# Last tile of the last stage in two column halves, its ScalarE tables loaded ahead, and gain rows awaited where used

## The edit

Three things change in `combine_and_embed`. VectorE no longer waits for the three rows together: it awaits the row of the first norm before its first use there, and the other two ahead of the loop over the gates. The eighth tile leaves the loop: its gate is biased, passed through the sigmoid, multiplied and squared in two halves of 512 columns, the first as soon as TensorE has finished the first half; VectorE adds the two sums of squares; GpSimd adds the first half into `x`, VectorE the second, and each is stored by itself. ScalarE runs a Sigmoid on one column with no use of its result before the tile, and a Sqrt in the same way after the second half's sigmoid.

```diff
--- before.py
+++ after.py
@@ -1652,7 +1652,10 @@
         def sb(name, shape):
             return ctx.enter_context(nc.sbuf_tensor(name, shape, F32))
 
+        post_g_loaded = sem("late_post_g_loaded")
         gains_loaded = sem("late_gains_loaded")
+        half_squared = sem("last_half_squared")
+        half_out = sem("last_half_out")
         choices_loaded = [sem(f"choices_loaded{b}") for b in range(2)]
         first_ready = sem("first_ready")
         y_ready = sem("y_ready")
@@ -1684,6 +1687,9 @@
         eps = m.eps[:, :]
 
         ys, gs = m.stat[:, 0:T], m.stat[:, T:2 * T]
+        last_squares, unused = m.stat[:, 2 * T:2 * T + 2], m.stat[:, 2 * T + 2:2 * T + 3]
+        halves = (slice(0, D // 2), slice(D // 2, D))
+        L = T - 1
 
         def pair(b):
 
@@ -1700,21 +1706,28 @@
                 sp.dma_start(choices[:, t % 2, :, :].rearrange("p k d -> p (k d)"), y_t[:, t, :]
                              ).then_inc(choices_loaded[t % 2], 16)
                 if t == 0:
-                    sp.dma_start(post_g[:, :], on_all(ffn_post_g)).then_inc(gains_loaded, 16)
+                    sp.dma_start(post_g[:, :], on_all(ffn_post_g)).then_inc(post_g_loaded, 16)
                     sp.dma_start(gate_b[:, :], on_all(b_ple_gate)).then_inc(gains_loaded, 16)
                     sp.dma_start(norm_g[:, :], on_all(ple_norm_g)).then_inc(gains_loaded, 16)
-            for t in range(T):
+            for t in range(L):
                 sp.wait_ge(out_ready, t + 1)
                 sp.dma_start(out_t[:, t, :], m.x_sb[:, t, :]).then_inc(out_stored, 16)
-            sp.wait_ge(out_stored, 16 * T)
+            sp.wait_ge(out_ready, T)
+            sp.dma_start(out_t[:, L, halves[0]], m.x_sb[:, L, halves[0]]).then_inc(out_stored, 16)
+            sp.wait_ge(half_out, 1)
+            sp.dma_start(out_t[:, L, halves[1]], m.x_sb[:, L, halves[1]]).then_inc(out_stored, 16)
+            sp.wait_ge(out_stored, 16 * (T + 1))
 
         @block.gpsimd
         def _(pool):
             g = nc.gpsimd
             step = Chain(m, pool, m.pool_step)
-            for t in range(T):
+            for t in range(L):
                 pool.wait_ge(embedding_ready, t + 1)
                 step(g.tensor_tensor(m.x_sb[:, t, :], m.x_sb[:, t, :], prod[:, t, :], ALU.add), out_ready)
+            pool.wait_ge(embedding_ready, T)
+            h = halves[0]
+            step(g.tensor_tensor(m.x_sb[:, L, h], m.x_sb[:, L, h], prod[:, L, h], ALU.add), out_ready)
 
         @block.scalar
         def _(act):
@@ -1768,11 +1781,25 @@
                     first_choice(t + 3)
                 if t + 1 < T:
                     inT_half(t + 1)
+                if t == L:
+                    break
                 act.wait_ge(gate_biased, t + 1)
                 step(s.activation(gate_row[:, :], gate_row[:, :], ACT.Sigmoid), gate_done)
                 act.wait_ge(gated, t + 1)
                 step(s.activation(m.junk[:, :], prod[:, t, :], ACT.Square, accum_out=gs[:, t:t + 1]))
                 step(s.activation(gs[:, t:t + 1], gs[:, t:t + 1], ACT.Sqrt, scale=1.0 / D, bias=eps), gated_root)
+
+            step(s.activation(unused, eps, ACT.Sigmoid))
+            for j, h in enumerate(halves):
+                act.wait_ge(gate_biased, T + j)
+                step(s.activation(gate_row[:, h], gate_row[:, h], ACT.Sigmoid), gate_done)
+                if j == 1:
+                    step(s.activation(unused, eps, ACT.Sqrt))
+                act.wait_ge(gated, T + j)
+                step(s.activation(m.junk[:, h], prod[:, L, h], ACT.Square, accum_out=last_squares[:, j:j + 1]),
+                     half_squared)
+            act.wait_ge(half_squared, 3)
+            step(s.activation(gs[:, L:T], gs[:, L:T], ACT.Sqrt, scale=1.0 / D, bias=eps), gated_root)
 
         @block.vector
         def _(dve):
@@ -1788,6 +1815,8 @@
                                                 ALU.add), y_ready if k == TOPK - 1 else None)
                 dve.wait_ge(y_root, t + 1)
                 step(v.reciprocal(ys[:, t:t + 1], ys[:, t:t + 1]))
+                if t == 0:
+                    dve.wait_ge(post_g_loaded, 16)
                 step(v.scalar_tensor_tensor(y, y, ys[:, t:t + 1], post_g[:, :], ALU.mult, ALU.mult))
                 step(v.tensor_tensor(m.x_sb[:, t, :], m.x_sb[:, t, :], y, ALU.add), x2_ready)
 
@@ -1803,23 +1832,40 @@
                 step(v.scalar_tensor_tensor(prod[:, t, :], prod[:, t, :], g, norm_g[:, :], ALU.mult, ALU.mult),
                      embedding_ready)
 
-            dve.wait_ge(gains_loaded, 48)
             combine(0)
             combine(1)
             inT_half(0)
-            for t in range(T + 1):
+            dve.wait_ge(gains_loaded, 32)
+            for t in range(T):
                 if t + 2 < T:
                     combine(t + 2)
                 if t + 1 < T:
                     inT_half(t + 1)
                 if t >= 1:
                     finish(t - 1)
-                if t < T:
+                if t < L:
                     dve.wait_ge(gate_psum, t + 1)
                     step(v.tensor_tensor(gate_row[:, :], pair(2 * (t % 2)), gate_b[:, :], ALU.add), gate_biased)
                     dve.wait_ge(gate_done, t + 1)
                     dve.wait_ge(proj_ready, t + 1)
                     step(v.tensor_tensor(prod[:, t, :], prod[:, t, :], gate_row[:, :], ALU.mult), gated)
+            for j, h in enumerate(halves):
+                dve.wait_ge(gate_psum, T + j)
+                step(v.tensor_tensor(gate_row[:, h], m.bank(2 * (L % 2) + j), gate_b[:, h], ALU.add), gate_biased)
+                if j == 0:
+                    dve.wait_ge(proj_ready, T)
+                dve.wait_ge(gate_done, T + j)
+                step(v.tensor_tensor(prod[:, L, h], prod[:, L, h], gate_row[:, h], ALU.mult), gated)
+            dve.wait_ge(half_squared, 2)
+            step(v.tensor_tensor(gs[:, L:T], last_squares[:, 0:1], last_squares[:, 1:2], ALU.add), half_squared)
+            g = gs[:, L:T]
+            dve.wait_ge(gated_root, T)
+            step(v.reciprocal(g, g))
+            for h in halves:
+                step(v.scalar_tensor_tensor(prod[:, L, h], prod[:, L, h], g, norm_g[:, h], ALU.mult, ALU.mult),
+                     embedding_ready)
+            step(v.tensor_tensor(m.x_sb[:, L, halves[1]], m.x_sb[:, L, halves[1]], prod[:, L, halves[1]], ALU.add),
+                 half_out)
 
         @block.tensor
         def _(pe):
@@ -1872,6 +1918,8 @@
                             transpose_x(t + 1)
                         last = mm(m.bank(2 * (t % 2) + j), inT[:, t % 2, k, :], late.w_gate[:, k, j * 512:(j + 1) * 512],
                                   start=(k == 0), stop=(k == KD - 1))
+                    if t == L and j == 0:
+                        last.then_inc(gate_psum, 1)
                 last.then_inc(gate_psum, 1)
```

## The computation

```python
def rmsnorm(x, g):
    xf = x.astype(jnp.float32)
    y = xf * lax.rsqrt(jnp.mean(xf * xf, axis=-1, keepdims=True) + EPS)
    return (y * g.astype(jnp.float32)).astype(x.dtype)

def reference(...):
    for i in range(DEPTH):          # DEPTH = 1
        ...
        y = moe(rmsnorm(x, ffn_pre_g[i]), ...)   # top 4 of 32 experts, summed per token with their gates
        x = x + rmsnorm(y, ffn_post_g[i])
        g = jax.nn.sigmoid(x @ w_ple_gate[i] + b_ple_gate[i])
        x = x + rmsnorm(g * (p[i] @ w_ple_proj[i]), ple_norm_g[i])
    return x
```

## Baseline

| what | before |
|---|---|
| median of three runs (lowest to highest) | 2577.91 us (2577.66 to 2580.3) |
| the profiled execution: its time, its span | 2569.53 us, 2567.6 us |
| granted TensorE clock, mean | 0.975 |
| busy PE / DVE / ACT / POOL, share of the span | 94% / 33% / 20% / 14% |

### Profiler output for the unedited kernel

How to read it: one execution, slowest core, us unless ns; L and a number is a source line. 1 busy time by engine, 2 the same in 40 slices (tenths; PEclk the granted TensorE clock), 3 DMA queues, 4 the chain that set the end, 5 groups by cost and what they waited for, 6 DMA issues and landing times. The chain is left out here.

```text
span 2567.6 us, 38899 instructions
## 1 busy us (share of the span) xinstructions
PE 2423.1 (94%) x13974; PEld 1881.6 (73%) x13975; DVE 842.3 (33%) x2004; ACT 521.1 (20%) x1028; POOL 351.6 (14%) x398
## 2 busy tenths in 40 slices
PE   8988999995799999999999999999999999999697
PEld 4544676454577699999999999878787878787343
DVE  2334666344111122222223322322222222222364
ACT  4333455121000101111111111010101111111344
POOL 2001300022101001111111111111111212121011
PEclk9999999996899999999999999999999999999899
DMA  5000100200534356567787887889888999997441
GB/s 189 1 0 9 71 1 1 101 34 19 193 114 179 129 185 238 208 242 242 256 289 267 300 281 265 320 310 325 311 321 313 322 318 324 325 316 271 169 145 41
DMA packets 252984, 510.11 MB, mean 199 GB/s; under 512 B 32072, under 2 KB 34136, under 8 KB 251856
## 3 DMA queue, kind: packets, MB, share of 16 engines
q1 hardware_dynamic: 221440, 474.97, 51.9%
q0 software_dynamic: 31472, 34.15, 3.9%
HBM read 518.25 MB, written 59.08 MB: 225 GB/s over the span
## 5 line engine op out<-in xcount | busy, mean ns | idle before, releaser
L1502 PE MATMUL ps<-rowsT,raw 128*128 128x128 f32 (+6 forms) x8192 | 1086.9, 295 | 12.4 <-issue 8.4
L1502 PEld LDWEIGHTS ps<-rowsT,raw 128*128 128x128 f32 x8192 | 1041.1, 192 | 65.9 <-issue 21.7
L1502 PE MATMUL ps<-act_f,raw 128*128 128x136 f32 (+5 forms) x1792 | 303.8, 324 | 0.0
L1502 PEld LDWEIGHTS ps<-act_f,raw 128*128 128x128 f32 x1792 | 261.2, 190 | 20.9
L1510 PE MATMUL ps<-raw,act_f 128*128 128x512 f32 x576 | 265.2, 593 | 0.0
L1379 POOL DMA_INDIRECT y_choices<-y_out,idx_now x96 | 95.8, 998 | 1117.4 <-ACT y_out L1400 656.7
L1391 ACT ACTIVATE rowsT<-ps 128x128 f32<-128x128 f32 (+2 forms) x264 | 80.6, 313 | 768.8 <-PE ps L1546 767.8
L1457 DVE TENSOR_SCALAR gate<-ps,bias_now 128x128 f32<-128x128 f32 (+2 forms) x256 | 99.9, 392 | 366.5 <-PE ps L1502 363.3
L1467 DVE TENSOR_SCALAR up<-ps,bias_now 128x128 f32<-128x128 f32 (+2 forms) x256 | 100.3, 392 | 347.2 <-PE ps L1502 346.6
L1417 ACT ACTIVATE sig<-gate 128x256 f32<-128x256 f32 (+2 forms) x128 | 61.7, 482 | 732.7 <-DVE gate L1457 732.7
L1510 PEld LDWEIGHTS ps<-raw,act_f 128*128 128x128 f32 x576 | 98.2, 191 | 100.0 <-issue 100.0
(11 more groups left out here) (274 smaller groups left out, 1815.1 us busy)
## 6 DMA issues: line engine op xcount, KB each, us to landing
raw<-in_w_gate_up SPq DMA_DIRECT2D x256, 1024.0 KB, 7.1
raw<-in_w_down SPq DMA_DIRECT2D x128, 1024.0 KB, 7.2
down_bias<-in_b_down SPq DMA_DIRECT2D x32, 512.0 KB, 6.1
choices<-y_choices SPq DMA_DIRECT2D x8, 2048.0 KB, 8.0
xa<-in_x SPq DMA_DIRECT2D x16, 512.0 KB, 10.3
ring<-in_w_in SPq DMA_DIRECT2D x4, 1440.0 KB, 16.2
ring<-in_w_out SPq DMA_DIRECT2D x2, 2048.0 KB, 10.3
h_rows<-ring SPq DMA_DIRECT2D x8, 512.0 KB, 2.6
```

Of the source, the lines that this page charges most:

```text
L1502: last = nc.tensor.matmul(bank[:, 0:n], raw[(u + k // 4) % RAW][:, k % 4, c * P:(c + 1) * P], x[:, k, 0:n], start=(k == 0), stop=(k == KD ...
```

## Forecast, written ahead of the run

A chain of waits was taken to pass through the last stage's start and its serial end; gains of 1.7 + 0.6 + 5.5 = 7.8 us from 2577.9 gave 2570.2 us, range 2567.8 to 2573.0.

## On the chip

Change in run time: -0.29%.

| | before | after |
|---|---|---|
| median (22 runs each) | 2577.31 us | 2566.45 us |
| ratio, 95% interval | | 0.9971 (0.9961 to 0.9981) |
| the profiled execution: its time, its span | 2569.53, 2567.6 us | 2571.51, 2569.9 us |
| granted TensorE clock, mean | 0.975 | 0.971 |

The account below looks back on a forecast made before the run.

Parts of the forecast that it names:

- The end's term: After TensorE's last matmul: halves and early tables leave 9.5 in place of 15.05 us, so 5.5 us less.
- the pricing of the last adds by their width alone: Behind the last matmul: steps in halves cost 0.6 to 0.7 us; two scalings and VectorE's add together 2.1 us.
- the store: At the kernel's end: 2.5 us for half the bytes, where it was 3.1 us behind GpSimd's end.
- The start's term: Start of the last stage: 1.7 us from an earlier first combine plus 0.6 us for TensorE's kept clock.
- half of another 1.3 us for a clock: Fifth projection: a shorter TensorE stop may keep the clock and give about 1.3 us, counted at half, 0.6 us.
- the step that took the 1.7 us as fixed: Last stage's start: ScalarE's square can move only 1.7 us, passed through eight dependent tiles to the end.
- The way to a slower kernel that was named: Third tile's earlier choices delay the second's by 2.8 us; 24 matmuls run slow (+11.3 us), giving 2586.5 us; slower 0.02.

Follow-up runs that it names:

- a second kernel: The kernel before with VectorE's waits moved and fifteen matmuls whose result nobody reads run ahead of the last stage; first gate matmul at 37.24 us, no timed ratio given.

## Afterwards

### Why the prediction was right in its sum, partly by luck: one term too large, the other no constant

The forecast was 2570.2 us, 7.8 us less than before, made up of 2.3 us at the start of the last stage and 5.5 us at its end. Measured was a ratio of 0.9971 (0.9961 to 0.9981), 7.5 us less (5 to 10), with a median of 2566.45 us.

**The main cause of the gain is the end of the kernel.** From TensorE's last matmul to the end of the span it took 15.05 us before and 10.68 after. With the last tile's part of the change alone this stretch was 10.69 us, and the kernel was 0.9985 (0.9972 to 0.9999) of the time before. The halves carry most of it: without the two early table loads the stretch was still 11.39 us, so the halves alone give 3.7 us and the early tables 0.7 on top. Two table loads of 1.28 us each left the path less than that: the halves had already put the Sigmoid table's load in TensorE's shadow, and the Sqrt table's load is still on the path, with VectorE's product of 0.69 us running beside it.

**The end's term was mis-sized: 5.5 us forecast, 4.4 measured.** I worked out 9.5 us for what stays behind the last matmul; it was 10.68. The step that failed is the pricing of the last adds by their width alone. VectorE's add of 512 columns was put at 0.7 us and took 1.63, which is 0.9 of the 1.2 us that were missing; the store, put at 2.5 us behind the last add, took 2.55. The add ran beside GpSimd's add of the other half, which itself took 1.76 us where half of GpSimd's 2.35 for 1024 columns is 1.2. The same slowing is seen in the product of the first half: 1.47 us beside an add of GpSimd, and 0.69 us in the kernel without early tables, where it came after that add was over. VectorE's bias step, which reads one of its inputs from PSUM, took 0.69 us with an add of GpSimd over nearly all of it. In the Trainium skill, SBUF — State Buffer, section "Who interferes with whom", this is a rule: "A DVE instruction with two SBUF inputs contends with a GpSimd instruction that reads SBUF", and one with at most one SBUF input, outside the modes that use two ports, does not; the trace agrees, with 1.47 against 0.69 us for the first kind and 0.69 for the second. One case stands apart: the second scaling, with two SBUF inputs as well, began 0.1 us ahead of GpSimd's add, ran beside it for 0.6 us, and took 0.75 us like the first, which ran without it. That the last add itself would take 0.7 us without GpSimd beside it was not run.

**The start's term was no constant.** The forecast let the first combine's earlier start move ScalarE's square by 1.7 us, as far as ScalarE's order allows, and counted half of another 1.3 us for a clock that TensorE would keep in a shorter stop. In executions like the profiled one before, both came: with VectorE's waits moved and nothing else, the first gate matmul came 37.13 us behind the stage's first load in place of 40.08, with a stop of 1.69 in place of 3.39 us and the fifth projection in 3.70 in place of 5.40 us. What failed is the step that took the 1.7 us as fixed. It is the distance between two chains: VectorE's, which the second norm's row released 12.9 to 13.2 us behind the first load in every run with the old wait, and that of TensorE and ScalarE, which moves with the time of the first projection (eight traced matmuls of the first tile of `p`). That time was 5.1 to 6.8 us from run to run, as the clock stood at 0.50 for more or less of it. ScalarE's wait for the first combine (VectorE's sum of the first tile's four expert outputs), which the moved waits take away, was 1.73, 0.85, 0.49 and 0.21 us in the four traces with the old wait, at first projections of 5.12, 6.17, 6.25 and 6.76 us. With the moved waits the first gate matmul comes 31.96 us plus the first projection's time behind the first load; with the old wait it comes at 38.9, or at 40.1 in the one trace where the clock was lost. The gain is so 2.95 us at 5.1 us, about 1.2 of it (40.1 less 38.9) with the lost clock, 0.8 at 6.2, and by the same sum 0.2 at 6.8. Why the clock stood at 0.50 for longer in one execution than in another stays open. So does whether the stop of 3.39 us itself cost the clock: in the run where TensorE was kept busy in its stop, the first projection took 6.25 us, and at 6.17 us the stop was only 2.50 us and the clock was kept.

**Nothing in between took part.** From the first gate matmul to the last it was 120.27 us before, 120.25 after and 120.24 in the kernels with one part of the change alone: the gain of the start passes to the end whole.

**The sum.** 4.4 us at the end and 0.2 to 3.0 at the start give 4.6 to 7.4 us, and the 7.5 us measured (5 to 10) lies at the upper edge. In the two profiled executions the last stage itself became 6.35 us shorter. The forecast's 7.8 us lies within the measured interval, but so would 6.7, the forecast's start with the end as measured: the interval does not show the 1.1 us by which the end was put too large, and that the sum came out so close is partly luck. What stays open is the mean of the start's share: the kernel with only the waits moved was at 1.0001 (0.9985 to 1.0017) of the time before, which allows anything from a gain of 3.9 us to a loss of 4.4.

**The way to a slower kernel that was named**, loads of the third tile's choices that hold up the second tile's, did not show: the loads landed in 7.9 to 15.5 us after the change and in 7.9 to 15.6 before, and TensorE's stop became shorter, not longer.

### What to carry to other kernels

Behind the last matmul this kernel was one serial chain, and cutting its last tile in halves, so that one half runs in TensorE's shadow, gave five times what the early table loads added (3.7 and 0.7 us). Two halves given to VectorE and GpSimd at the same time were not priced by width here, where VectorE's add had both inputs in SBUF (1.63 us for 512 columns): look for a place in the trace where the two already overlap. A wait that one profile shows may be much shorter in the next execution (here 1.73 and 0.21 us); before its whole length is forecast, ask what the other chain into that place depends on.

### What was not expected of the hardware

- The slow beginning of TensorE at the same place of the same program varied: the first projection took 5.12, 5.17, 5.28, 6.15, 6.17, 6.25 and 6.76 us, at a granted clock of 0.50 (1.2 GHz) and then 1.00 (2.4 GHz).
- Keeping TensorE busy did not hold the clock over a short gap: after 13.04 us of matmuls at 1.00, a stop of 2.26 us and 1.09 us of transposes, the clock was 0.50; in a second kernel it was 0.96 over the transposes after such a stop (2.25 us) and 0.50 in the projection behind them. Stops of 1.69, 1.86 and 2.50 us ahead of the fifth projection, among projections at 1.00, were followed by 3.70 us for it; a stop of 3.39 us by 5.40.
- VectorE's product of 512 columns took 0.69 us, and 1.47 us beside an add of GpSimd, while VectorE's bias from PSUM stayed at 0.69 beside one. A scaling that began 0.1 us ahead of GpSimd's add took 0.75 us, no longer than one without it.
